# Packed tables, row squares added on GpSimd, and another order of weights and gates around attention in a decoder block on eight cores

## The chip, the cores and the metric

The kernel runs on the eight cores of one Trainium2 chip. Every core runs the same program on its own 64 of the 512 tokens, and no core waits for another. The metric is the device time of the slowest core in microseconds. Each core has TensorE (PE, and PEld for its weight loads), VectorE (DVE), ScalarE (ACT), GpSimd (POOL) and SyncE (SP), whose instructions here are only DMA issues. All transfers of a core share 16 DMA engines.

## The reference, cut to what matters

Everything is float32. `x` is 512 x 1024, `c` is one row of 1024.

```python
mod = silu(c) @ w_ada + b_ada                    # 6 rows of 1024: shift1, scale1, gate1, shift2, scale2, gate2
xn = rmsnorm(h, g_pre1) * (1 + scale1) + shift1
x_pool, q_lat, kv_lat, k_rope, gate_a, gate_b = split(xn @ w_in)      # 512 | 256 | 128 | 32 | 1024 | 1024
y_pool = multiscale_pool(x_pool, w_pool_group, pool_scale) @ w_pool_o # windows 2, 4, 8, 16
y_mla  = latent_attention(q_lat, kv_lat, k_rope, ...) @ w_mla_o       # 8 heads, causal, rotary keys shared
merged = sigmoid(gate_a) * y_pool + sigmoid(gate_b) * y_mla
h = h + gate1 * rmsnorm(merged @ w_out, g_post1)
xn2 = rmsnorm(h, g_pre2) * (1 + scale2) + shift2
q = (xn2 @ w_query).reshape(b, s, 8, 256)        # 8 retrieval heads
s1, s2 = q[..., :128] . sub_keys1, q[..., 128:] . sub_keys2   # 128 keys each, top 16 of each,
                                                 # top 16 of the 16 x 16 sums -> eidx, gate = softmax
act = xn2 . expert_u[eidx]                       # 128 experts for every token
y2 = sum(gate * gelu(act) * expert_v[eidx])
h = h + gate2 * rmsnorm(y2, g_post2)
```

## The kernel before, in words

A core needs the keys and values of all 512 tokens, so it loads the whole of `x` (`xa`, transposed, in two halves) beside its own window of 80 tokens (`xw`: 16 of the past and 64 of its own).

**The weight stream.** 50 blocks of 1 MB come through a ring of 8 slots, in the order of `STREAM`. Blocks are of two kinds. The 24 modulation blocks A0 to A23 hold `w_ada`; VectorE multiplies each with silu(c) in four instructions (`ada_block`, L544) and adds into `mod`, and TensorE later sums that over the partitions with a matrix of ones (`ada_sum_columns`, `ada_sum_rows`). The 26 blocks W0 to W25 are read by TensorE: W0, W1 for the pool channels, W2 to W9 for the gates (two blocks for one `gate_half`), W10, W11 for `w_pool_o`, W12, W13 for `w_mla_o`, W14 to W17 for `w_out`, W18 to W25 for the query. SP issues block number j of the stream only when block j - 8 has been read (L320: it waits on `s_ada` or `s_wused`), strictly in order, so one block that is read late holds all that stand behind it.

**Order of the work.** Every engine's program is written out by hand. First come the modulation columns of scale1 and shift1, in two halves of 512 rows. With each half ScalarE squares and scales `xa`, VectorE norms `xw`, and TensorE forms the latents of all 512 tokens (`latw` with `xa`, 128x160), those of q (128x64), and a bias row from shift1 (`shift_bc`, 128x160), each for four slices k of the input. The mean square of each of the 512 rows comes from 32 matmuls of one column (`row_squares`, 64 instructions in the trace, since a float32 matmul is two). Then follow the norms of the latents, q's way up (`wq`), the transposes of kv and key, the absorbed query (`wkT`), four score products with the softmax on VectorE and ScalarE, the context (bank 7), mixer A's band, group and gates in between, the merge, `w_out`, the second norm, and the query for the first pair of heads. From the first routing on, GpSimd gathers 64 times 128 rows of experts (1 MB, 8 KB a row) into 8 buffers; for each VectorE does one dot product (L779), ScalarE three small steps, TensorE two products (L802).

**Small tables.** After W1, SP issues 16 small tables (L328, L330) before it goes on with the stream, all on one semaphore, which VectorE waits for before the latents' norms.

Of the kernel before, what the change touches and what calls it, by code (L numbers as in the profile page):

```python
# [36 lines left out]
KH = 2  # L44
# [15 lines left out]
STREAM = [("A", i) for i in range(4)] + [("W", 0)] + [("A", i) for i in range(4, 8)] + [("W", 1)]  # L60
X_AFTER = (("A", 3), ("A", 5))
LAT_AFTER = (("W", 0), ("A", 7))
for _i in range(W_GATE, W_PO, 2):
    STREAM += [("W", _i), ("W", _i + 1), ("A", A_ROWS + _i - W_GATE), ("A", A_ROWS + _i - W_GATE + 1)]
# [13 lines left out]

LATE_ADA = (6, 9, 12, 15)
# [4 lines left out]
def build(nc, xa_in, xw_in, x_rows, c_col, b_ada, g_pre1, g_post1, g_pre2, g_post2, g_q, g_kv, wstream, lat_w, q_up,  # L84
          k_upT, v_up, w_group, pool_scale, keys, pool_band, rope_k, rope_q, ident_in, token_in, place_in, iota_in, fold_in,
          expert_uv, out):
    base = (nc.sbuf_base + 31) // 32 * 32
    ctx = ExitStack()
    with ctx:
# [3 lines left out]
        def at(name, kb, shape, dt=F32):  # L93
# [8 lines left out]
        wq = at("wq", 31.5, [P, 2, HEADS, P])  # L102
        sqx = at("sqx", 39.5, [P, ND, SEQ])
        pr = at("pr", 39.5, [P, PAIRS, SEQ])
        prT = at("prT", 47.5, [P, KCH, PAIRS, P])
        ctxT = at("ctxT", 55.5, [P, HEADS, TOK])
        qa = at("qa", 57.5, [P, HEADS, TOK])
        kvT = at("kvT", 59.5, [P, SEQ])
        krT = at("krT", 61.5, [P, SEQ])
        lat = at("lat", 63.5, [P, KCH, KVR])  # L110
        kvr = at("kvr", 66, [P, KCH, KV_LORA])
        kr4 = at("kr4", 68, [P, KCH, 4, ROPE])
        qh = at("qh", 70, [P, HEADS, TOK])
        wkT = at("wkT", 72, [NOPE, HEADS, KV_LORA])
        wv = at("wv", 76, [P, HEADS, VH])
        mask = at("mask", 78, [P, SEQ])
        kvbias = at("kvbias", 80, [P, KVR])
        xpool = at("xpool", 81, [WIN, HALF])
        band = at("band", 83, [WIN, POOL_G, TOK])
        wgr = at("wgr", 84, [P, POOL_G, P])  # L120
# [7 lines left out]
        rope_k_sb = at("rope_k_sb", 94.5, [P, 2, KCH, ROPE])  # L128
        rope_q_sb = at("rope_q_sb", 95.5, [P, TOK])
        gkv = at("gkv", 96, [P, KV_LORA])  # L130
# [4 lines left out]
        csm = at("csm", 100.5, [P, 2, ND])  # L135
        gcol = at("gcol", 100.5625, [P, ND])
        mcol = at("mcol", 100.59375, [P, 2, ND])
        gq = at("gq", 100.65625, [P, 2])
        psc = at("psc", 100.6875, [P, POOL_G])
# [6 lines left out]
        place = at("place", 100.9375, [P, 1])  # L146
        token = at("token", 55.5, [1, SEQ])
# [5 lines left out]
        gains = at("gains", 189, [1, 3, D])  # L153
        h = at("h", 201, [P, HALF])
        ident = at("ident", 205, [P, P])
        ones = at("ones", 205.5, [P, P])
        fold = at("fold", 206, [P, P])
        iota = at("iota", 206.5, [P, TOPK])
# [36 lines left out]
        s_gc = sem("gain_column_loaded")  # L195
# [4 lines left out]
        s_row = sem("rows_loaded")  # L200
        s_gains = sem("gains_loaded")
# [12 lines left out]
        s_sqx = sem("x_squared")  # L214
        s_rss = sem("row_squares_psum")
# [76 lines left out]
        TABLES = ((gq[:], g_q), (rope_k_sb[:], rope_k), (wq[:], q_up), (rope_q_sb[NOPE:P, :], rope_q),  # L292
                  (wkT[:], k_upT), (band[:], pool_band), (wgr[:], w_group), (psc[:], pool_scale), (wv[:], v_up),
                  (token[:], token_in), (place[:], place_in), (ident[:], ident_in), (fold[:], fold_in), (iota[:], iota_in))
        N_TAB = len(TABLES) + 1
# [16 lines left out]
        def _(sp):  # L312
            sp.dma_start(csm[:, 0, :], c_col).then_inc(s_c, 16)
            sp.dma_start(xw[:], xw_in).then_inc(s_xw, 16)
            for j, (kind, b) in enumerate(STREAM):
# [6 lines left out]
                for dst, src, after, loaded in ((xa, xa_in, X_AFTER, s_x), (latw, lat_w, LAT_AFTER, s_lat_w)):  # L322
                    if (kind, b) in after:
                        i = after.index((kind, b))
                        k = slice(4 * i, 4 * i + 4)
                        sp.dma_start(dst[:, k, :], src[:, k, :]).then_inc(loaded[i], 16)
                if (kind, b) == ("W", 1):
                    sp.dma_start(gkv[:], g_kv.to_broadcast([P, KV_LORA])).then_inc(s_tab, 16)  # L328
                    for dst, src in TABLES:
                        sp.dma_start(dst, src).then_inc(s_tab, 16)  # L330
                if (kind, b) == ("A", A_ROWS + 5):
                    for i, src in enumerate((g_post1, g_pre2, g_post2)):
                        sp.dma_start(gains[:, i, :], src).then_inc(s_gains, 16)
                    sp.dma_start(h[:], x_rows).then_inc(s_row, 16)
# [10 lines left out]
        def _(pool):  # L345
# [5 lines left out]
            for k in range(ND):  # L351
                pool.wait_ge(s_modc, 2 * (k // 4) + 2)
                nc.gpsimd.tensor_copy(shift_bc[:, k, :], mcol[:, 1, k:k + 1].to_broadcast([P, P])).then_inc(s_sbc, 1)  # L353
# [167 lines left out]
        def _(dve):  # L521
# [72 lines left out]
            for half in range(2):  # L594
                if half:
                    for i in range(4, 7):
                        ada_block(i)
# [89 lines left out]
            for i in range(16, A_LAST):  # L687
                ada_block(i)
# [454 lines left out]
```

## Time and profile before

| | |
|---|---|
| device time, median of 3 runs | 400.82 us (399.55 to 401.17) |
| profiled execution, slowest core | span 399.3 us (cores 392.3 to 399.3) |
| PE, DVE, ACT, POOL busy | 65%, 55%, 26%, 20% |
| DMA | 127.76 MB, mean 320 GB/s over the span |
| of it gathers of experts | 67.11 MB |
| the chain that ended last | DMA 42%, PE 31%, DVE 16% |

The profiled execution's time outside its span is not shown; the median of the runs is 1.5 us above the span. PE's 65% counts waiting matmuls in a pipeline and says little. Part 2 of the page shows DMA at 9 tenths or more in nearly all of its 40 slices, with one slice of 3 tenths at about 120 us.

### The profile page before, as it was taken

The page shows a single profiled execution, that of the slowest core. Times are in us where ns is not written, and L with a number is a line of the kernel's source. Part 1 is how long each engine was busy: PE and PEld are TensorE (multiplying, and loading weights), DVE is VectorE, ACT ScalarE, POOL GpSimd, SP SyncE. Part 2 cuts the span into 40 slices and gives each one's busy share as a digit, 9 for nine tenths or more (in the row PEclk, how much of TensorE's full clock was granted, in tenths as well). Part 3 has the DMA queues.
Part 4 walks back from the last instruction along what each step waited for, and adds up shares of the span by engine and source line. Part 5 has one row for each costly group of instructions (what it writes and reads, how often), then busy time and mean ns, then how long its engine had stood idle before and what let it go on. Part 6 is the DMA issues. An engine that isn't in the chain of part 4 may idle for free.

```text
span 399.3 us, 3107 instructions; the slowest of 8 cores (392.3 to 399.3 us)
## 1 busy us (share of the span) xinstructions
PE 261.5 (65%) x972; PEld 107.1 (27%) x972; DVE 218.3 (55%) x463; ACT 104.8 (26%) x290; POOL 81.1 (20%) x81
## 2 busy tenths in 40 slices
PE   2229969969999975788242755837565185666664
PEld 2229869435424321344000100101100020100011
DVE  0956331685729279243179966894346943344334
ACT  3040120200311221133214322253321443222324
POOL 5000001000000000004231633425323154322200
PEclk9999756969657999599655855567555576555556
DMA  7999989999993999999999999999999999999991
GB/s 185 324 335 341 314 227 328 337 351 346 339 349 121 361 310 332 349 341 348 340 346 344 332 312 346 345 341 346 335 346 338 336 307 345 343 341 341 346 359 74
DMA packets 20012, 127.76 MB, mean 320 GB/s; under 512 B 3078, under 2 KB 3926, under 8 KB 5018
## 3 DMA queue, kind: packets, MB, share of 16 engines
q0 software_dynamic: 9360, 67.11, 49.0%
q1 hardware_dynamic: 10344, 60.30, 45.4%
q10 hardware_dynamic: 292, 0.16, 0.1%
q8 instruction: 7, 0.11, 0.1%
q14 instruction: 9, 0.07, 0.1%
HBM read 127.30 MB, written 0.26 MB: 319 GB/s over the span
## 4 chain that ended last, share of the span: by engine, by line
DMA 42%; PE 31%; DVE 16%; ACT 4%; issue 3%; SPq 1%; POOL 1%; DVEq 0%; POOLq 0%
DMA raw<-in_expert_uv,eidx 32%; PE bank L802 24%; PE bank L853 7%; DMA latw<-in_lat_w 6%; DMA ring<-in_wstream 5%; DVE raw L779 4%; DVE mod L544 3%; POOL raw L364 1%; ACT wd L509 1%; SPq L320 1%; ACT wg L505 1%; ACT L487 1%; DVE cand L747 1%; DVE cand L750 1%; PE bank L975 1%
## 5 line engine op out<-in xcount | busy, mean ns | idle before, releaser
L802 PE MATMUL bank<-raw,wd 128*64 128x512 f32 x256 | 112.2, 992 | 88.1 <-ACT wd L509 87.8
L779 DVE SCALAR_TENSOR_TENSOR raw<-raw,xn2d 128x1024 f32<-128x1024 f32 x64 | 77.7, 1224 | 88.1 <-DMA raw<-in_expert_uv,eidx 87.9
L364 POOL DMA_INDIRECT raw<-in_expert_uv,eidx x63 | 71.6, 1136 | 236.5 <-DVE eidx L754 121.2
L544 DVE SCALAR_TENSOR_TENSOR mod<-ring,csm,mod 128x512 f32<-128x512 f32 x96 | 72.1, 751 | 21.4 <-DMA ring<-in_wstream 18.7
L802 PEld LDWEIGHTS bank<-raw,wd 128*64 128x64 f32 x256 | 19.9, 197 | 179.5 <-ACT wd L509 168.8
L501 ACT ACTIVATE gel<-actv 128x1 f32<-128x1 f32 x64 | 12.9, 201 | 134.5 <-DVE raw L779 134.5
L802 PE MATMUL bank<-ring,xw 128*64 128x512 f32 (+1 forms) x80 | 25.3, 694 | 0.7 <-DMA ring<-in_wstream 0.7
L509 ACT ACTIVATE wd<-fold,wg 128x64 f32<-128x64 f32 x64 | 22.2, 348 | 2.1
L505 ACT ACTIVATE wg<-gate,gel 128x1 f32<-128x1 f32 x64 | 18.8, 294 | 2.1
L802 PE MATMUL bank<-ones,mod 128*128 128x1 f32 x32 | 7.4, 354 | 15.1 <-DVE mod L544 15.1
L853 PE MATMUL bank<-latw,xa 128*128 128x160 f32 x64 | 14.2, 383 | 2.7 <-DMA latw<-in_lat_w 2.7
L802 PE MATMUL bank<-ring,xn2T 128*64 128x256 f32 x128 | 14.6, 382 | 0.0
L853 PEld LDWEIGHTS bank<-latw,xa 128*128 128x128 f32 x64 | 12.9, 258 | 2.8 <-DMA latw<-in_lat_w 2.8
L353 POOL COPY shift_bc<-mcol 128x128 f32<-128x128 f32 x8 | 2.0, 290 | 54.2 <-DVE mcol L561 54.2
L802 PEld LDWEIGHTS bank<-ring,xw 128*64 128x64 f32 (+1 forms) x80 | 7.7, 163 | 17.4 <-issue 17.4
L853 PEld LDWEIGHTS bank<-ones,sqx 128*128 128x128 f32 x64 | 11.4, 281 | 0.5 <-issue 0.5
L802 PEld LDWEIGHTS bank<-ones,mod 128*128 128x128 f32 x32 | 7.2, 329 | 15.5 <-DVE mod L544 15.5
L853 PE MATMUL bank<-ones,sqx 128*128 128x1 f32 x64 | 11.3, 313 | 0.0
L802 PEld LDWEIGHTS bank<-ring,xn2T 128*64 128x64 f32 x128 | 9.0, 139 | 5.6 <-issue 1.5
L393 ACT ACTIVATE sqx<-xa 128x512 f32<-128x512 f32 x8 | 4.4, 617 | 20.4 <-DMA xa<-in_xa 20.4
L398 ACT ACTIVATE xa<-xa,mcol 128x512 f32<-128x512 f32 x8 | 5.1, 708 | 15.0 <-DVE mcol L558 15.0
L802 PE MATMUL bank<-kvT,qa 128*128 128x512 f32 x8 | 8.3, 1142 | 0.7 <-ACT qa L428 0.7
(178 smaller groups left out, 248.0 us busy)
## 6 DMA issues: line engine op xcount, KB each, us to landing
ring<-in_wstream SPq DMA_DIRECT2D x50, 1024.0 KB, 17.5
xa<-in_xa SPq DMA_DIRECT2D x2, 1024.0 KB, 25.5
latw<-in_lat_w SPq DMA_DIRECT2D x2, 832.0 KB, 28.7
wq<-in_q_up SPq DMA_DIRECT2D x1, 1024.0 KB
key_sb<-in_keys SPq DMA_DIRECT2D x1, 1024.0 KB, 13.9
raw<-in_expert_uv,eidx POOLq DMA_INDIRECT x63, 19.7
xw<-in_xw SPq DMA_DIRECT2D x1, 320.0 KB, 4.7
wkT<-in_k_upT SPq DMA_DIRECT2D x1, 256.0 KB
```

What stands on the lines that cost most here:

```text
L320: sp.dma_start(ring[:, j % RING, :, :], wstream[j].rearrange("p (k n) -> p k n", k=4)).then_inc(s_ring[j % RING], 16)
L364: nc.gpsimd.indirect_dma_start(raw[:, n % NB].rearrange("p a d -> p (a d)"), None, expert_uv, index).then_inc(s_got[n % NB], 16)
L393: a.activation(sqx[:, k, :], xa[:, k, :], ACT.Square).then_inc(s_sqx, 1)
L398: a.activation(xa[:, k, :], xa[:, k, :], ACT.Copy, scale=mcol[:, 0, k:k + 1]).then_inc(s_xs, 1)
L487: a.activation(gexp[:, 1, :], gexp[:, 0, :], ACT.Exp).then_inc(s_ge, 1)
L501: a.activation(gel[:, col], actv[:, col], ACT.Gelu_apprx_tanh).then_inc(s_gelu, 1)
L505: a.activation(wg[:, col], gate[:, p % 2, k:k + 1], ACT.Copy, scale=gel[:, col]).then_inc(s_wg, 1)
L509: a.activation(wd[:, n % NWD, :], fold[:, 0:TOK], ACT.Copy, scale=wg[:, col]).then_inc(s_wd, 1)
L544: last = v.scalar_tensor_tensor(m, ring[:, ring_slot("A", i), k, :], csm[:, 1, 4 * kh + k:4 * kh + k + 1], m, ALU.mult, ALU.add)
L779: v.scalar_tensor_tensor(raw[:, n % NB, 0, :], raw[:, n % NB, 0, :], 1.0, xn2d[:].rearrange("p e n -> p (e n)"), ALU.mult, ALU.mult, accum ...
L802: return nc.tensor.matmul(o, l, r, start=bool(first), stop=bool(last))
L853: return nc.tensor.matmul(o, l, r, start=bool(clears), stop=bool(last), skip_group_check=True)
```

## The change

The small tables become one (`tab`, 128x3783), one of the identity, fold and iota (`keep`), and one row of positions and gains (`rows`); SP issues them with `wkT` after A7 instead of after W1. `c` and `g_pre1` are one transfer on ScalarE's queue. The stream has A0 to A7 first, then W0, W1, then A8 to A11 ahead of W2 to W5. GpSimd adds the squares of the eight slices up (`sqx`), so TensorE sums the rows with 4 matmuls instead of 32. On TensorE the q latents of the second half come behind that, the two pool halves go behind the latents, and three of the four gate halves behind the scores. The blocks A8 to A15 sit in other places of VectorE's program, A16 to A19 behind `h`'s update.

```diff
-STREAM = [("A", i) for i in range(4)] + [("W", 0)] + [("A", i) for i in range(4, 8)] + [("W", 1)]
+STREAM = [("A", i) for i in range(A_ROWS)] + [("W", 0), ("W", 1)]
-for _i in range(W_GATE, W_PO, 2):
-    STREAM += [("W", _i), ("W", _i + 1), ("A", A_ROWS + _i - W_GATE), ("A", A_ROWS + _i - W_GATE + 1)]
+STREAM += [("A", i) for i in range(A_ROWS, A_ROWS + 4)] + [("W", i) for i in range(W_GATE, W_GATE + 4)]
+for _i in range(4, 8, 2):
+    STREAM += [("A", A_ROWS + _i + _j) for _j in range(2)] + [("W", W_GATE + _i + _j) for _j in range(2)]
...
+                if (kind, b) == TABLES_AFTER:
+                    sp.dma_start(tab[:], tab_in).then_inc(s_tab, 16)
+                    sp.dma_start(wkT[:], k_upT).then_inc(s_wk, 16)
+                    sp.dma_start(keep[:], keep_in).then_inc(s_keep, 16)
+                    sp.dma_start(rows[:], row_in).then_inc(s_rows, 16)
...
+                    pool.wait_ge(s_sqx, k + 1)
+                    if k >= 2:
+                        pool.wait_ge(s_sqs, k - 1)
+                    nc.gpsimd.tensor_tensor(sqx[:, 0, :], sqx[:, 0, :], sqx[:, k, :], ALU.add).then_inc(s_sqs, 1)
...
-                row_squares(0)
-                row_squares(1)
+            pe.wait_ge(s_sqs, ND - 1)
+            for i in range(KCH):
+                last = matmul(bank[0][:, i:i + 1], sqx[:, 0, i * P:(i + 1) * P], ones[:, 0:1], True, True)
+            last.then_inc(s_rss, 1)
+            ada_sum_columns(3)
+            for k in range(4, 8):
+                q_latents(k)
+                kv_bias(k)
...
-            dve.wait_ge(s_bias_rows, 16)
-            ada_block(8)
-            ada_block(9)
-            dve.wait_ge(s_tab, 16 * N_TAB)
+            dve.wait_ge(s_tab, 16)
...
+            for p in range(3):
+                score_rope(p, True, False)
+            pe.wait_ge(s_qa, 1)
+            for p in range(3):
+                score_latent(p, False, True).then_inc(s_att, 1)
+            score_rope(3, True, False)
+            score_latent(3, False, True).then_inc(s_att, 1)
+            gate_half(0, 0)
...
+            gate_half(1, 0)
+            ada_sum_rows(0)
+            gate_half(1, 1)
```

SP's program, from the first block of the stream: before, the tables stand between W1 (the last `x1` row) and W2.

```order
11 L320 DMA ring<-in_wstream 128x2048
12 L328 DMA gkv<-in_g_kv 128x128
13 L330 DMA gq<-in_g_q 128x2
14 L330 DMA rope_k_sb<-in_rope_k 128x256
15 L330 DMA wq<-in_q_up 128x2048
16 L330 DMA rope_q_sb<-in_rope_q 64x64
```

After, they are four and stand behind A7.

```order
9 L321 DMA ring<-in_wstream 128x2048 x2
10 L331 DMA tab<-in_tab 128x3783
11 L332 DMA wkT<-in_k_upT 64x1024
12 L333 DMA keep<-in_keep 128x272
13 L334 DMA rows<-in_row 1x3584
14 L321 DMA ring<-in_wstream 128x2048 x12
```

So the small transfers go ahead of W0, and the stream follows them without a break in the program.

TensorE's program around the scores (`ring,xw 64x512` is a gate half, `ring,xw 80x512` a pool half, `kvT,qa` and `krT,qh` the scores). Before:

```order
37 L802 MATMUL bank<-ring,xw 64x512 x8
38 L802 MATMUL bank<-qlT,wq 128x64 x16
39 L802 MATMUL bank<-ring,xw 64x512 x8
40 L802 MATMUL bank<-mx,wgr 128x64 x4
41 L802 MATMUL bank<-qh,wkT 128x64 x8
42 L802 MATMUL bank<-kvT,qa 128x512
43 L802 MATMUL bank<-krT,qh 128x512
```

After:

```order
28 L811 MATMUL bank<-ring,xw 80x512 x4
29 L811 MATMUL bank<-qlT,tab 128x64 x16
30 L938 MATMUL bank<-keep,kvr 128x128 x4
31 L942 MATMUL bank<-keep,kr_62 128x128 x4
32 L811 MATMUL bank<-ring,xw 80x512 x4
33 L811 MATMUL bank<-qh,wkT 128x64 x8
34 L811 MATMUL bank<-rows,ones 128x512
35 L811 MATMUL bank<-krT,qh 128x512 x3
36 L811 MATMUL bank<-kvT,qa 128x512 x3
37 L811 MATMUL bank<-krT,qh 128x512
38 L811 MATMUL bank<-kvT,qa 128x512
39 L811 MATMUL bank<-ring,xw 64x512 x8
```

Before, three gate halves stand ahead of the scores and one behind; after, none stands ahead, and the first reader of W2 comes behind the last score.

## Rows read from the trace of the kernel before

**Rows 1.** Head of the page.

```profile
span 399.3 us, 3107 instructions; the slowest of 8 cores (392.3 to 399.3 us)
```

**Rows 2.** Stretches, core 6: length, busy of five engines, clock, DMA share, GB/s.

```profile
0.00:44.00 44.00, 22.17 (x107) 19.62 (x107) 23.06 (x37) 10.60 (x17) 6.63 (x12) 1.00 0.93 299
44.00:60.00 16.00, 12.66 (x67) 12.58 (x66) 4.34 (x8) 2.76 (x5) 0.00 (x0) 0.55 0.94 255
60.00:120.00 60.00, 54.98 (x214) 29.70 (x215) 31.49 (x61) 9.42 (x27) 1.00 (x4) 0.76 0.99 342
120.00:128.00 8.00, 7.39 (x32) 3.01 (x30) 7.67 (x16) 1.97 (x4) 0.00 (x0) 0.75 0.21 72
140.00:390.00 250.00, 148.98 (x496) 37.10 (x492) 143.74 (x330) 72.91 (x222) 73.45 (x65) 0.63 0.99 339
```

**Rows 3.** Packets, from the page.

```profile
DMA packets 20012, 127.76 MB, mean 320 GB/s; under 512 B 3078, under 2 KB 3926, under 8 KB 5018
```

**Rows 4.** SP's waits: us in total, times, longest.

```profile
SPq L320 <- PE bank L802: 89.5, 13, 20.1
```

**Rows 5.** Instructions of SP in order of time: start, us.

```profile
53.34 2.33 SPq L330 DMA_DIRECT2D iota<-in_iota  x1
55.71 18.96 SPq L320 DMA_DIRECT2D ring<-in_wstream  x8
```

**Rows 6.** The chain that ended last: start, us, what.

```profile
43.08 11.13 PE bank L853 x64
```

**Rows 7.** VectorE and TensorE, one modulation block and its columns.

```profile
42.02 3.11 DVE L544 SCALAR_TENSOR_TENSOR mod<-ring,csm,mod 128x512 f32<-128x512 f32 x4 [2.93 <-DMA ring<-in_wstream]
59.26 1.87 PE L802 MATMUL bank<-ones,mod 128*128 128x1 f32 x8 [3.34 <-DVE mod L544]
```

**Rows 8.** GpSimd, the longest memset.

```profile
2.63 3.52 POOL L348 MEMSET mod<- 128x4096 f32 x1
```

**Rows 9.** TensorE, pieces that stand ahead of the scores.

```profile
63.26 0.95 PE L853 MATMUL bank<-xw,latw 128*128 128x64 f32 x4
64.01 0.85 PE L802 MATMUL bank<-latw,shift_bc 128*128 128x160 f32 x2
...
66.39 0.55 PE L853 MATMUL bank<-xw,latw 128*128 128x64 f32 x4
66.78 0.49 PE L802 MATMUL bank<-latw,shift_bc 128*128 128x160 f32 x2
...
39.48 3.60 PE L802 MATMUL bank<-ring,xw 128*80 128x512 f32 x8
...
91.91 3.79 PE L802 MATMUL bank<-qlT,wq 128*128 128x64 f32 x32
...
83.86 1.06 PE L920 MATMUL bank<-ident,kr 128*128 128x128 f32 x4
...
101.05 2.00 PE L802 MATMUL bank<-qh,wkT 64*128 64x64 f32 x16
```

**Rows 10.** The stretch of the scores on core 6.

```profile
104.00:120.00 16.00, 16.00 (x18) 3.97 (x20) 6.07 (x10) 3.31 (x7) 0.00 (x0) 0.50 0.99 348
```

**Rows 11.** The same on core 5.

```profile
99.00:108.00 9.00, 8.72 (x18) 2.56 (x20) 6.15 (x10) 3.85 (x8) 0.00 (x0) 1.00 0.99 344
```

**Rows 12.** Pieces that stand behind the scores.

```profile
119.76 5.74 PE L802 MATMUL bank<-ring,xw 128*64 128x512 f32 x16
...
96.43 3.65 PE L802 MATMUL bank<-ring,xw 128*64 128x512 f32 x16 [0.74 <-DMA ring<-in_wstream]
...
125.43 1.97 PE L952 MATMUL bank<-ident,pr 128*128 128x128 f32 x16
128.27 3.67 PE L802 MATMUL bank<-prT,kvr 128*128 128x512 f32 x8 [0.87 <-DVE prT L673]
...
100.02 1.11 PE L802 MATMUL bank<-mx,wgr 128*128 128x64 f32 x8
...
131.98 0.60 ACT L438 ACTIVATE ctxT<-bank 128x512 f32<-128x512 f32 x1 [4.39 <-PE bank L802]
```

More of the change, by code:

```diff
@@ L686, in _ @@
             v.tensor_tensor(sg[:, 0, :], sg[:, 0, :], sg[:, 1, :], ALU.add).then_inc(s_mg, 1)
[L687 to L688 removed]
+            ada_rows(SHIFT2)
             dve.wait_ge(s_mod, 2)
@@ L700, in _ @@
             v.tensor_tensor(h[:], h[:], xn2[:], ALU.add).then_inc(s_h1, 1)
+            for i in range(16, A_LAST):
+                ada_block(i)
             dve.wait_ge(s_h1, 1)
@@ new lines, in latents, with q_latents @@
+            def latents(k):
+                pe.wait_ge(s_xs, k + 1)
+                for i in range(KCH):
+                    last = beside(bank[2 + i][:, 0:KVR], xa[:, k, i * P:(i + 1) * P], latw[:, k, 0:KVR], k == 0, k == ND - 1)
+                    if k == ND - 1:
+                        last.then_inc(s_kvp, 1)
+            def q_latents(k):
+                pe.wait_ge(s_xn, k + 1)
+                for i in range(2):
+                    last = beside(bank[2 + i][:, Q_AT:Q_AT + TOK], latw[:, k, KVR + i * P:KVR + (i + 1) * P],
+                                  xw[:, k, PAST:WIN], False, k == ND - 1)
+                if k == ND - 1:
+                    last.then_inc(s_qp, 1)
@@ new lines, in kv_bias @@
+            def kv_bias(k):
+                pe.wait_ge(s_sbc, k + 1)
+                last = matmul(bank[1][:, 0:KVR], shift_bc[:, k, :], latw[:, k, 0:KVR], k == 0, k == ND - 1)
+                if k == ND - 1:
+                    last.then_inc(s_kvb, 1)
+            ada_sum_columns(0)
+            ada_sum_columns(1)
+            pe.wait_ge(s_lat_w[0], 16)
+            for k in range(4):
+                latents(k)
+                q_latents(k)
+                kv_bias(k)
+            ada_sum_columns(2)
@@ L958, in _ @@
             last.then_inc(s_ctxp, 1)
+            pe.wait_ge(s_mx, 1)
+            for g in range(POOL_G):
+                last = matmul(bank[6][:, (POOL_G + g) * TOK:(POOL_G + g + 1) * TOK], wgr[:, g, :], mx[:, g, :], True, True)
+            last.then_inc(s_yp, 1)
             pe.wait_ge(s_ctx, 1)
@@ L1116, in own @@
         pos = first + np.arange(P) % TOK
+        mixed = {
+            **tables, "band": np.pad(band(first), ((0, P - WIN), (0, 0), (0, 0))),
+            "rope_q": np.pad(np.concatenate([cos[mine].T, sin[mine].T]), ((NOPE, 0), (0, 0))),
+            "place": pos[:, None].astype(f),
+        }
         return {
```

342 lines of the change are left out of this document (161 added, 181 removed).

## The prediction

> **What bounds the kernel now.** I read the head of the page first: the slowest core takes 399.3 us, the fastest 392.3 [rows 1]. Then I cut the slowest core's span into stretches [rows 2], which is the view that decides. The reader is to see DMA share 0.99 and 339 to 342 GB/s in 60 to 120 and in 140 to 390: the core is bound by what it loads, 127.76 MB [rows 3]. Transfers fall short in two places only. In 44 to 60 it is 255 GB/s, in 120 to 128 it is 72 GB/s. Against 342 these cost 16 x (1 - 255/342) = 4.1 us and 8 x (1 - 72/342) = 6.3 us. Nothing that an engine saves counts unless it shortens one of these two, or opens another.
>
> The first dip is the 16 small tables. SP leaves them at 55.7 us [rows 5], the share stays at 0.94 while the bytes fall, and the page counts 3078 packets under 512 B [rows 3]. The chain of waits runs through TensorE's 11.13 us of one-column products at that time [rows 6]. The second dip is attention. SP's own waits are led by TensorE, 89.5 us in 13 waits, the longest 20.1 [rows 4]: all blocks that fit the eight slots have landed, and the next slot is freed by the gate half that stands behind the scores and ends at 125.5 [rows 12].
>
> **The yardstick.** Call T the time at which the stream would have landed W13 (block 29 of the order, counted from 0, in both kernels) and goes on with W14. In before the stream starts again at about 127.5, after the gate half of 119.8 to 125.5. From there everything is the same work: 399.3 - 127.5 = 271.8 us. So the span after is T + 271.8, as long as DMA is saturated behind T. It is: the second norm waits for A19, which lands some 25 us after T, and the first gather follows about as far ahead of the last blocks A20 to A23 as before.
>
> **T if nothing stalls.** Bytes through W7 are 22 blocks of 1.05 MB, `xw` 0.33, `xa` 2.10, `latw` 1.70, and 2.35 of tables: 29.55 MB. By 44 us 44 x 0.299 = 13.2 are in [rows 2], the other 16.4 take 48 us at 0.342, so W7 lands at 91.8. Eight more blocks and `h` take 25.4 us: T = 117.2. The tables gain 0.07 MB of padding, 0.2 us. That is the bound on the gain: 10.3 us.
>
> **Packing, and order of the stream.** The 4.1 us come back, I take all of it; the bounds are 0 (if the dip were HBM's and not the small packets') and 4.1. Issue time on SP is hidden by transfers already queued.
>
> **When TensorE reaches the scores.** Each step goes by rows, and where the clock decides I give both ends.
> - A7 is now the 12.5th MB; at 0.299 that is 41.9 us, and a block is usable some 2.6 us behind its bytes (A6, at 11.7 MB, was used at 42.0 [rows 7]): 44.5. VectorE 3.1, its columns 1.9 [rows 7]: 49.6.
> - Row squares: 64 instructions in 11.13 us become 8, some 1.4 us, in the wait for A7. GpSimd's seven adds of 128x512 are not in the trace. Lower bound: its memset does 4096 columns in 3.52 us [rows 8], so 0.44 us; upper: four times VectorE's 0.78 for a two-input instruction of this size [rows 7], 3.1. I take 1.2. The last four start at about 36.3, when `xa`'s second half lands, and end at 41; by the upper bound at 49, 1.3 us late.
> - q latents and bias of four slices: 0.95 + 0.85 each at half clock, 0.55 + 0.49 at full [rows 9]: 4.2 to 7.2, I take 6.2, as before had the clock at half from 45.5 to 66 (0.55 mean in 44 to 60 [rows 2]): 56.4 with the start.
> - q's copy, square and sum: 1.6, to 58.0. Pool half 3.6 to 61.6. q's way up 3.79 to 65.4. Two groups of transposes, 1.06 each at half, 1.9 in all: 67.3. Second pool half 3.6 to 7.2, I take 5.4: 72.7. Absorbed query 2.0: 74.7 [rows 9]. Positions, one 512-column product, 1.0 to 2.1: S = 76.3.
> VectorE's side is shorter (latents' rows, norms, 5 us from 56.6), because A8 and A9 are out of its way.
>
> **From the scores to T.** In before the eight products took 16 us of an unbroken stretch at granted clock 0.50 on core 6 [rows 10], and 8.5 us at 1.00 on core 5 [rows 11], 1.2 against 2.4 GHz. In before a clock drop came right behind small products and a wait for ScalarE. The new order has two such places, q's way up with the transposes, and the absorbed query with positions. The metric is the slowest of eight cores, so I take half clock: scores 16.1 to 92.4, then gate half (0,0) 5.74 [rows 12]. It ends at T1 = 98.1.
>
> T1 is what the stream waits for. The eight slots then hold W2 to W5, A12, A13, W6, W7, and W2 is read by nobody before T1; the modulation blocks behind it cannot help, since SP's issues are in order. DMA is idle from 91.8 to 98. After T1: transposes 2.0, band 1.1, gate half 3.7, context 3.7, group 1.1, two copies on ScalarE 1.5, heads' output 0.7, gate half 3.7 [rows 12], where the copies and the output are my estimates from rows of that size: 17.5 us, then A13 and W6, W7 are read, and W11 to W13 may go out, 9.2 us at 3.07 a block plus 0.8 to start. T = 98.1 + 27.5 = 125.6. In those 27.5 us DMA could move nine blocks and moves eight.
>
> **The sum.** 125.6 + 271.8 = 397.4, against 399.3: 1.9 us less. Of the 10.3 us that were open, the hole ahead of T1 and its echo at W11 take 8.4. The median of the runs lies 1.5 us above the profiled span; I add 0.4 because a core other than 6 can now be last, its own T later. Forecast: 399.3 us. By GpSimd's bounds 399.3 to 400.6, by the clock's before the scores (S from 73.4 to 79) 396.4 to 402. Of a time the measurement tells about 0.5% from no change, 398.8 to 402.8 here.
>
> **Rivals.**
> 1. *The clock holds, and the stall is gone.* With full clock throughout, S = 73.4, scores 8.5, gate half 3.65: T1 = 85.6, 6 us ahead of W7's landing. Then T = 117.2 and the span 389.0; core 5, which lost little in before, sets 390 to 392, so about 393 us as a time. For: cores that kept their clock in before lost nothing at attention [rows 11], and the scores now stand right behind a 512-column stretch. Against: it needs all eight cores.
> 2. *The clock stays at half from the q latents to the gates: slower.* Place: the first gate half. Latents end at 57.5, pool halves 7.2 each, transposes 2.2, positions 2.1: S = 83.6, and T1 = 105.4. T = 132.9, span 404.7, time 406. It is slower than before from T1 = 102 on (T above 129.8). For: before, half clock lasted 20 us at a stretch, through 16 us of dense scores. Against: gate halves in before brought it back each time, and the pool halves are as dense.
> 3. *GpSimd's adds slow VectorE down.* If the seven adds doubled the three modulation blocks beside them (A5 to A7, 3.1 us each [rows 7]), A7 is done up to 5.3 us later, and T1 and T by as much: 402.7 span, 404 as a time. In before GpSimd had nothing but 2 us of copies there, so nothing speaks for or against.
>
> The Trainium skill speaks against that edit: GPSIMD Engine Reference, "Performance versus the Vector engine", has GpSimd about twice as slow as VectorE in an elementwise two-input operation, and its Specifications say that the two share SBUF ports, with contention where VectorE's instruction has two SBUF inputs, as a modulation block has. By the page's 4497 ns for 2048 columns one add would be an estimated 1.1 us and the sum above the same; by its contention rule rival 3 would be the outcome. No row of before shows an add on GpSimd.
>
> **How the numbers follow.** The forecast's case (half clock in the scores on the last core, hole moved to 92 to 98) has 0.50; its own range is 396.5 to 402.5, of which 0.17 lies below 398.8, 0.25 within, 0.08 above 402.8 or close to it. Rival 1 has 0.27, all faster. Rival 2 has 0.17, all slower. Rival 3 has 0.06, split. So faster 0.44, same 0.28, slower 0.28. The range for 8 times in 10 takes rival 1 whole and goes into rival 2: 391.5 to 405.
>
> **What would show it.** In the stretches of the changed kernel: 44 to 60 back at 330 to 342 GB/s (packing right), packets under 512 B down by a thousand or more. TensorE's scores starting at 73 to 79 instead of 103.7. Clock in the scores 0.50 and a hole of about 6 us that begins near 92 and ends when the first gate half does, with a short one at about 116: forecast. No hole, DMA at 0.99 from 60 to the end: rival 1. A VectorE instruction of a modulation block at over 1 us while GpSimd adds: rival 3. I am wrong altogether if DMA's rate behind T differs from 339 GB/s, if the gathers start so early or late that they leave holes of their own, or if A7 is used later than 48.

## The result, and where the time went

The changed kernel takes 396.01 us (395.70 to 396.52, 4 runs) against 400.46 us (399.55 to 401.17, 4 runs) for the kernel before: ratio 0.9883, interval 0.9856 to 0.9911, some 4.5 us less. In two later series it had ratios of 0.9899 and 0.9924. The forecast was 399.3 us. Times in this document are medians of all executions of a kernel; the ratios and their intervals leave out the slow ones, in which one half of the chip took some per cent longer at a lower clock.

The head of the page after, with its count of packets:

```profile
span 393.9 us, 2996 instructions; the slowest of 8 cores (391.3 to 393.9 us)
...
DMA packets 18389, 127.81 MB, mean 324 GB/s; under 512 B 2179, under 2 KB 2563, under 8 KB 3395
```

The stretches of its slowest core, core 0, answer to [rows 2] (the columns are the same):

```profile
0.00:44.00 44.00, 21.46 (x109) 21.13 (x110) 24.11 (x38) 13.17 (x21) 16.19 (x19) 0.97 0.94 304
44.00:60.00 16.00, 14.30 (x70) 11.19 (x69) 9.74 (x32) 2.70 (x13) 1.00 (x4) 0.71 1.00 332
60.00:120.00 60.00, 53.81 (x230) 24.12 (x228) 38.91 (x61) 11.64 (x23) 0.00 (x0) 0.90 1.00 339
120.00:128.00 8.00, 5.17 (x24) 2.03 (x24) 2.05 (x4) 0.32 (x1) 0.00 (x0) 1.00 0.97 343
140.00:380.00 240.00, 135.44 (x438) 33.23 (x438) 138.79 (x321) 69.07 (x213) 73.02 (x65) 0.61 0.99 337
380.00:394.00 14.00, 6.73 (x16) 1.31 (x14) 4.64 (x10) 4.97 (x14) 0.00 (x0) 0.62 0.22 79
```

Read the last column against [rows 2]. Both dips are gone: 44 to 60 went from 255 to 332 GB/s, 120 to 128 from 72 to 343. No hole has opened at 92. Bytes worth 10 us have come forward, and yet the span is only 5.4 us shorter. That is the question of this study.

This sets the slowest core of one execution against the slowest of another, and core 6 of before is an extreme: over its eight cores the rate in 44 to 60 was 253 to 313 GB/s, mean 286, and three of them (1, 2 and 5) had no hole at attention. On the mean of the eight cores the profiled span went from 395.0 to 392.8. In the two later series, with more executions, the mean over the cores fell by 3.2 and 2.6 us and the slowest core by 4.1 and 3.3: most of the gain is common to all cores, and the rest is that the slowest now lies nearer to the others.

TensorE around the scores shows why there is no hole at 92 (start, us, what; core 0 of after):

```profile
66.78 3.60 PE L811 MATMUL bank<-ring,xw 128*80 128x512 f32 x8
70.30 2.00 PE L811 MATMUL bank<-qh,wkT 64*128 64x64 f32 x16
72.23 1.12 PE L811 MATMUL bank<-rows,ones 1*128 1x512 f32 x2
73.28 3.40 PE L811 MATMUL bank<-krT,qh 64*128 64x512 f32 x6
76.61 5.49 PE L811 MATMUL bank<-kvT,qa 128*128 128x512 f32 x6
82.03 1.22 PE L811 MATMUL bank<-krT,qh 64*128 64x512 f32 x2
83.17 1.12 PE L811 MATMUL bank<-kvT,qa 128*128 128x512 f32 x2
84.23 3.65 PE L811 MATMUL bank<-ring,xw 128*64 128x512 f32 x16
```

A pair of instructions takes 1.12 us at a granted clock of 1.00 (2.4 GHz) and 2.07 at 0.50 (1.2 GHz), as on core 6 of before:

```profile
103.73 2.07 PE L802 MATMUL bank<-kvT,qa 128*128 128x512 f32 x2 [0.69 <-ACT qa L428]
```

On core 0 of after the scores start at 73.3 and take 10.9 us: half clock in the middle, full clock again before they end. The first gate half ends at T1 = 87.9, on the other seven cores between 84.1 and 88.2, while the bytes of W7 are in at 92.7. So the stream does not stand still ahead of T: the bytes through W13 are in at T = 118.0.

Behind T the two kernels differ, which the prediction had ruled out. VectorE of after, core 0:

```profile
138.91 0.16 DVE L702 RECIPROCAL stat<-stat 128x1 f32<-128x1 f32 x1 [11.38 <-ACT stat L467]
139.11 0.75 DVE L543 SCALAR_TENSOR_TENSOR xn<-bank,stat,mod 128x512 f32<-128x512 f32 x1
139.90 0.69 DVE L707 TENSOR_TENSOR h<-h,xn 128x512 f32<-128x512 f32 x1
140.51 12.56 DVE L555 SCALAR_TENSOR_TENSOR mod<-ring,csm,mod 128x512 f32<-128x512 f32 x16
157.18 0.69 DVE L581 COPY mod<-bank 128x512 f32<-128x512 f32 x1 [4.12 <-PE bank L811]
```

VectorE is idle for 11.38 us ahead of the reciprocal, and then the blocks A16 to A19 (12.56 us) stand between `h` and scale2, on the chain to the first gather. The first gather of after goes out at 179.1 on core 0. Over the eight cores it is 177.0 to 181.8, mean 179.4; in before it was 176.7 to 183.6, mean 179.0. The stream is ahead by up to 9.5 us (T = 118.0 against 127.5 on core 6 of before; on the mean of the cores by some 4), the gathers are not, and what is left of the stream does not always bridge the gap. Core 2 of after shows it:

```profile
175.00:180.00 5.00, 4.04 (x42) 2.49 (x38) 4.69 (x20) 2.65 (x5) 0.00 (x0) 1.00 1.02 320
180.00:185.00 5.00, 4.04 (x41) 2.48 (x38) 1.95 (x7) 1.16 (x3) 2.56 (x3) 1.00 0.79 251
```

### The profile page after: what moved, and what is told of

It is laid out like the page before. It is cut to its first block, busy times and chain, and to the rows that moved or that the text cites. A ratio compares the mean times of both kernels' runs of the same rounds, so it can differ in the third digit from the quotient of the medians.

```text
span 393.9 us, 2996 instructions; the slowest of 8 cores (391.3 to 393.9 us)
## 1 busy us (share of the span) xinstructions
PE 244.6 (62%) x916; PEld 95.6 (24%) x916; DVE 219.3 (56%) x463; ACT 104.6 (27%) x290; POOL 90.2 (23%) x88
## 4 chain that ended last, share of the span: by engine, by line
DMA 50%; PE 22%; DVE 14%; issue 5%; ACT 4%; POOL 2%; SPq 2%; DVEq 0%; POOLq 0%
DMA raw<-in_expert_uv,eidx 33%; PE bank L811 20%; DMA ring<-in_wstream 17%; DVE raw L788 3%; DVE mod L555 2%; POOL raw L375 2%; SPq L321 1%; ACT wd L520 1%; ACT wg L516 1%; ACT L498 1%; PE bank L852 1%; DVE cand L756 1%; DVE cand L759 1%; ACT junk L458 1%; DVE picks L761 1%
## 5 line engine op out<-in xcount | busy, mean ns | idle before, releaser
L555 DVE SCALAR_TENSOR_TENSOR mod<-ring,csm,mod 128x512 f32<-128x512 f32 x96 | 73.1, 762 | 6.8 <-DMA ring<-in_wstream 2.9
L811 PEld LDWEIGHTS bank<-raw,wd 128*64 128x64 f32 x256 | 19.8, 197 | 176.7 <-ACT wd L520 167.6
L811 PE MATMUL bank<-ring,xw 128*64 128x512 f32 (+1 forms) x80 | 26.3, 681 | 2.9 <-DMA ring<-in_wstream 2.9
L520 ACT ACTIVATE wd<-keep,wg 128x64 f32<-128x64 f32 x64 | 22.3, 348 | 2.1
L361 POOL TENSOR_TENSOR sqx<-sqx 128x512 f32<-128x512 f32 x7 | 9.6, 1370 | 25.4 <-ACT sqx L404 24.6
L811 PE MATMUL bank<-rows,ones 1*64 1x512 f32 (+1 forms) x14 | 6.1, 883 | 11.2 <-issue 11.2
L811 PE MATMUL bank<-ones,mod 128*128 128x1 f32 x32 | 5.7, 300 | 10.7 <-DVE mod L555 10.7
L811 PE MATMUL bank<-sqw,ones 128*128 128x80 f32 x16 | 3.7, 424 | 11.0 <-ACT sqw L397 11.0
L811 PE MATMUL bank<-ring,mT 128*64 128x512 f32 x32 | 7.3, 598 | 2.4 <-DMA ring<-in_wstream 1.7
L811 PEld LDWEIGHTS bank<-ones,mod 128*128 128x128 f32 x32 | 5.5, 260 | 11.1 <-DVE mod L555 11.1
L719 DVE MAX8 top_v<-sc 128x8 f32<-128x128 f32 x8 | 1.9, 284 | 9.7 <-ACT sc L493 9.7
```

The costliest lines, as they stand in the source:

```text
L361: nc.gpsimd.tensor_tensor(sqx[:, 0, :], sqx[:, 0, :], sqx[:, k, :], ALU.add).then_inc(s_sqs, 1)
L520: a.activation(wd[:, n % NWD, :], fold[:, 0:TOK], ACT.Copy, scale=wg[:, col]).then_inc(s_wd, 1)
L555: last = v.scalar_tensor_tensor(m, ring[:, ring_slot("A", i), k, :], csm[:, 2, 4 * kh + k:4 * kh + k + 1], m, ALU.mult, ALU.add)
L811: return nc.tensor.matmul(o, l, r, start=bool(first), stop=bool(last))
```

## The experiments

Twelve runs were made, in three series, each with the kernel before on the same chip; three of them repeat a kernel. The ratio is to the kernel before.

**Yardsticks.** The changed kernel itself ran in two of the series.

> The changed kernel itself, timed beside the parts. Ratio to before 0.988 by the measurement so far; any theory expects 0.985 to 0.991. It is the reference for the other runs of this series.

Measured: 396.91 us, ratio 0.9899 (0.9876 to 0.9922).

> The changed kernel once more, as a yardstick for the three kernels run beside it. All theories: 396 to 397.5 us, ratio to before 0.988 to 0.990. The first gather near 179 us, DMA share below 0.95 somewhere in 180 to 190 on most cores.

Measured: 397.81 us, ratio 0.9924 (0.9895 to 0.9953). That is 0.3 us and 0.002 above what was expected. On six of its cores the share in 180 to 185 is at or below 0.91. The gain holds; by the three series it is between 3 and 5 us.

### What the row squares are worth

The changed kernel without GpSimd's adds:

```diff
-                    nc.gpsimd.tensor_tensor(sqx[:, 0, :], sqx[:, 0, :], sqx[:, k, :], ALU.add).then_inc(s_sqs, 1)
...
-                last = matmul(bank[0][:, i:i + 1], sqx[:, 0, i * P:(i + 1) * P], ones[:, 0:1], True, True)
+                for k in range(ND):
+                    last = matmul(bank[0][:, i:i + 1], sqx[:, k, i * P:(i + 1) * P], ones[:, 0:1], k == 0, k == ND - 1)
```

> The changed kernel with the row squares as 32 one-column matmuls on TensorE again (behind the latents of the second half), no adds on GpSimd. Theory R (DMA binds, TensorE's early part has slack until the first gate half must free W2): the scores start some 6 to 11 us later, the first gate half then ends at 94 to 99 instead of 88, a hole in DMA of 2 to 7 us opens at 92, and the first gather is issued later than the stream ends; time 3 to 8 us above the changed kernel. Rival (slack everywhere): under 1 us. Rival (GpSimd's adds disturb VectorE): up to 1 us faster.

Measured: 402.11 us, ratio 1.0008 (0.9994 to 1.0022). The whole gain is lost, 5.2 us beside the changed kernel of that series. TensorE, core 5:

```profile
44.89 9.24 PE L803 MATMUL bank<-ones,sqx 128*128 128x1 f32 x64
...
73.22 3.60 PE L803 MATMUL bank<-ring,xw 128*80 128x512 f32 x8
...
90.72 3.65 PE L803 MATMUL bank<-ring,xw 128*64 128x512 f32 x16
```

and the stretches of the same core, with DMA share and GB/s at the end:

```profile
76.00:82.00 6.00, 6.00 (x24) 3.19 (x23) 5.74 (x8) 1.88 (x2) 0.00 (x0) 0.87 0.56 180
82.00:104.00 22.00, 22.00 (x76) 9.02 (x76) 14.58 (x26) 4.79 (x11) 0.00 (x0) 0.86 0.98 304
```

9.2 us of one-column products make the second pool half end at 76.8 instead of 70.3, and the first gate half at 94.4 instead of 87.9. On this core the hole is at 76 to 82 and not at 92 (five of the other cores have a smaller one between 93 and 98 as well): block 17 of the order can only be issued when W1, block 9, has been read, and the second pool half is what reads W1. Whether this hole is the cause was tested by moving that pool half up, in the same kernel:

```diff
             pool_half(0)
+            pool_half(1)
...
-            pool_half(1)
```

> The kernel whose row squares are summed by TensorE alone (it ran at 402.1 us, a loss of the whole gain), with the second pool half moved directly behind the first, ahead of q's way up and the transposes. In that kernel DMA fell to 180 GB/s in 76 to 82, where the second pool half ended at 76.8. Theory A, the stream waited for W1: block 17 of the order cannot go out before W1 is read, and it was read 6 us later than in the changed kernel. Then that hole is gone here, W1 being read near 73, the first gate half still ends near 94, and the time falls to 398.5 to 400.5. Theory B, the loss came through the late first gate half (T1 94.3 instead of 87.9) alone: the hole only moves to 92 to 95, and the time stays at 401 to 402.5.

Measured: 402.53 us, ratio 1.0039 (1.0019 to 1.0058). The trace is of its fastest execution, 399.20 us. Core 6 of it:

```profile
60.00:82.00 22.00, 21.32 (x99) 14.41 (x98) 12.20 (x30) 5.22 (x16) 0.00 (x0) 0.81 0.99 334
82.00:94.00 12.00, 12.00 (x24) 3.98 (x24) 11.54 (x17) 2.29 (x6) 0.00 (x0) 0.73 0.95 316
94.00:98.00 4.00, 4.00 (x30) 2.52 (x26) 3.67 (x12) 2.70 (x7) 0.00 (x0) 1.00 0.12 51
```

The hole at 76 to 82 is gone, as theory A said, and the time is not better, as theory B said. The hole has moved behind W7's landing; the first gate half ends at 95.9 here, on the other cores at 90.8 to 94.0. So the loss stays when the wait for W1 is gone: a late first gate half goes with the whole loss, and W1 was a second wait in its shadow. That the loss lies in the stream ahead of T, and not in TensorE's later work behind it, follows from the kernel without GpSimd's adds: its W13 came some 6.5 us later than in the changed kernel (mean of the cores), and behind that byte it needed 274.3 us, no more than the changed kernel (275.4). My hope for theory A was wrong.

### What the packing is worth

Packed tables put into the kernel before, at their old place in the stream:

```diff
-                    sp.dma_start(gkv[:], g_kv.to_broadcast([P, KV_LORA])).then_inc(s_tab, 16)
-                    for dst, src in TABLES:
-                        sp.dma_start(dst, src).then_inc(s_tab, 16)
+                    sp.dma_start(tab[:], tab_in).then_inc(s_tab, 16)
+                    sp.dma_start(wkT[:], k_upT).then_inc(s_tab, 16)
+                    sp.dma_start(keep[:], keep_in).then_inc(s_tab, 16)
```

> The kernel before with the packed tables alone (same place behind W1, same stream, same programs otherwise). Theory P: the stretch 44 to 60 us is back at 330 GB/s or more, everything behind comes up to 4 us earlier, and the time falls by 1 to 4 us, less than the whole dip where the attention stall (in the kernel before it begins when the ring is full) takes some of it again. If packing were the whole change: ratio 0.988 as for the changed kernel. Rival Q: no change from before.

Measured: 400.85 us, ratio 0.9995 (0.9976 to 1.0014). Its slowest core, core 1:

```profile
44.00:60.00 16.00, 12.66 (x75) 12.58 (x75) 6.30 (x13) 2.76 (x5) 0.37 (x2) 0.61 1.00 321
...
104.00:116.00 12.00, 12.00 (x14) 2.79 (x14) 4.22 (x7) 2.34 (x6) 0.00 (x0) 0.50 1.00 343
116.00:128.00 12.00, 10.54 (x40) 4.39 (x36) 10.37 (x20) 2.35 (x5) 0.00 (x0) 0.87 0.62 194
```

The dip of 44 to 60 is back at 321, worth 16 x (66/342) = 3.1 us between the two slowest cores; on the mean of the eight cores it went from 286 to 319, 1.5 us. The 1 to 4 us that theory P expected did not come, rival Q held: by the interval it is anything from 1.0 us less to 0.6 us more. The stream comes to the hole of attention earlier and waits there for the same scores, at clock 0.50 for most of them on seven of the eight cores. The other way round, the changed kernel with its tables in 16 pieces again:

```diff
-                    sp.dma_start(tab[:], tab_in).then_inc(s_tab, 16)
+                    for part in parts[:-2] + [slice(parts[-2].start, parts[-1].stop)]:
+                        sp.dma_start(tab[:, part], tab_in[:, part]).then_inc(s_tab, 16)
...
```

> The changed kernel with its three packed tables moved in 16 pieces as before (same bytes, same place behind A7). Theory P (small packets cost DMA time that nothing gives back): between 40 and 60 us the rate falls to some 255 to 300 GB/s, all bytes behind are 2 to 4 us late, time 2 to 4 us above the changed kernel. Rival Q (the dip of before was HBM's, or is absorbed by slack further on): under 1 us.

Measured: 397.69 us, ratio 0.9914 (0.9894 to 0.9934), 0.8 us above the changed kernel of that series, which the intervals do not tell from nothing; theory P had 2 to 4. In 44 to 60 its core 6 moves 290 GB/s, some 2 us of bytes, as do three more cores (286 to 294); the other four move 317 to 320. Where the dip is and what it costs in bytes is shown, its worth in time is not settled between 0 and 2 us.

### What the first gate half and the clock are worth

The changed kernel with all score products done twice, the first pass overwritten:

```diff
+            pe.wait_ge(s_qa, 1)
+            for p in range(PAIRS):
+                score_rope(p, True, False)
+                score_latent(p, False, True)
...
```

> The changed kernel with all eight score products done twice, the first pass overwritten by the second, so that the first gate half ends later and nothing else is touched. In the changed kernel it ends at 84 to 88 on the eight cores while W7 lands at 92.7. Theory (the prediction's yardstick: the stream stands still from W7's landing to the end of the first gate half, and again at W11 to W13): with full clock the half ends near 96.4, the hole is 92.7 to 97 and W13 lands at 124 to 126 instead of 118.0; with half clock in part of the scores it ends at 100 to 104 and W13 lands at 128 to 131. Time 400 to 405 us, 4 to 9 above the changed kernel. Rival: the ring's slack and later waits swallow it, 396 to 398 us.

Measured: 409.68 us, ratio 1.0187 (1.0156 to 1.0218). Spans and mean clock of two of its cores:

```profile
core 1: 392.0 us, clock 0.737
...
core 7: 407.9 us, clock 0.678
```

Core 7 in stretches:

```profile
72.00:88.00 16.00, 16.00 (x19) 4.08 (x18) 5.08 (x7) 1.60 (x2) 0.00 (x0) 0.56 0.99 344
88.00:94.00 6.00, 6.00 (x8) 1.90 (x8) 0.00 (x0) 0.00 (x0) 0.00 (x0) 0.50 0.68 236
94.00:104.00 10.00, 10.00 (x27) 3.11 (x26) 7.64 (x16) 3.60 (x9) 0.00 (x0) 0.81 0.00 0
```

and core 1:

```profile
72.00:88.00 16.00, 16.00 (x37) 5.13 (x38) 7.95 (x12) 2.02 (x5) 0.00 (x0) 1.00 1.00 346
88.00:94.00 6.00, 6.00 (x42) 3.69 (x40) 4.92 (x14) 2.77 (x7) 0.00 (x0) 1.00 0.89 307
```

This one run holds both cases of the prediction. Core 1 kept full clock, its first gate half ended at 90.7, there were only short holes (307 GB/s in 88 to 94), its bytes through W13 were in at 118.1, and it is done at 392.0. On the seven others the clock was 0.50 for over 20 us, the half ended at 101 to 104, DMA moved nothing for up to 10 us, and they needed 402.5 to 407.9. With T = T1 + 27.5 and 275.9 us behind it, core 7 (T1 = 103.9) comes to 407.3, and the seven cores together to 1.2 us more than measured on the mean, at most 3.9 on one. So the mechanism of my forecast is real and its 27.5 us about right; with the forecast's own 271.8 behind T core 7 would come to 403.2, which is 4.7 too low. The changed kernel did not enter this case in any of its three profiled executions. The time lies above my 400 to 405, and not through the clock: the half ended at 101 to 104, as I had expected for half clock, but W13 landed at up to 133.6 (I had said 128 to 131), and my range fits the prediction's 271.8 us behind it, where these seven cores needed 270.7 to 274.4 and the slowest the most.

The other half of the edit, three gate halves ahead of the scores again:

```diff
+            gate_half(0, 0)
+            gate_half(0, 1)
+            gate_half(1, 0)
             for p in range(3):
                 score_rope(p, True, False)
...
```

> The changed kernel with three of the four gate halves ahead of the scores again, as before, all else as changed. Theory: gate half (1,0) needs W7, which is usable at about 95.3, so the scores start near 99 instead of 73, the softmax ends 20 us later, A12 (behind it in VectorE's program) is read near 115 and holds block 26 of the order, so DMA idles for 5 to 10 us somewhere in 105 to 118: 401 to 406 us, the whole gain lost. Rival: the order of the gates is worth little because A8 to A11 and the early W blocks are read early anyway: within 1.5 us of the changed kernel, 396 to 398. On the clock: if scores behind long 512-column stretches are what kept half clock through the scores of before, the granted clock is 0.50 for 15 us or more in them on some of the cores here; if it was chance by chip, it is back within 7 us on all.

Measured: 418.21 us, ratio 1.0411 (1.0367 to 1.0455). VectorE and SP of its core 2, then the stretch:

```profile
107.74 0.70 DVE L669 TENSOR_TENSOR bank<-bank,mask 128x512 f32<-128x512 f32 x1 [28.80 <-PE bank L811]
...
118.16 3.11 DVE L555 SCALAR_TENSOR_TENSOR mod<-ring,csm,mod 128x512 f32<-128x512 f32 x4
...
121.30 8.09 SPq L321 DMA_DIRECT2D ring<-in_wstream  x4
...
108.00:120.00 12.00, 11.96 (x53) 5.67 (x52) 10.75 (x22) 4.79 (x11) 0.00 (x0) 1.00 0.01 3
```

The chain is the one expected (A12 stands behind the softmax, and SP issues its next block in the very moment it has been read, 121.3), but I had put A12 at 115 and the hole at 5 to 10 us; it is 15 or more, and the loss three times what I said (418.21 against 401 to 406). VectorE waited 28.8 us for the scores. The new weight order needs the new place of the gates: with the old place it is worse than the kernel before. The other half, the new place with the old order, was not run. On the clock: the scores stand right behind a 512-column gate half here and run at full clock on all eight cores. So long 512-column work ahead of the scores does not by itself keep the clock at half, as one theory of this run had it. It does not speak against the prediction's own reason, a drop behind small products and a wait for ScalarE: in before these stand directly ahead of the scores (103.73 above, and `qh,wkT` at 101.05 in [rows 9]), and here they do not. Behind them the granted clock fell here too, at 70.2 to 75.9, and it was back at 1.00 before the scores began.

The kernel before, with half of its score products (its output leaves the rotary part of the scores out):

```diff
-                matmul(bank[2 + p][:], qa[:, 2 * p:2 * p + 2, :], kvT[:], True, False)
-                matmul(bank[2 + p][:], qh[NOPE:P, 2 * p:2 * p + 2, :], krT[NOPE:P, :], False, True).then_inc(s_att, 1)
+                matmul(bank[2 + p][:], qa[:, 2 * p:2 * p + 2, :], kvT[:], True, True).then_inc(s_att, 1)
```

> The kernel before without the rotary half of the score products (four of the eight; the output leaves the rotary part of the scores out). Theory: the hole of attention (120 to 128 on core 6) is set by the scores' end, so 4 us of products less at full clock and 8 at half take 4 to 6 us off the slowest core and nearly nothing from cores that had no hole: 395.5 to 397.5 us, ratio 0.985 to 0.992. Rival: something else behind the scores, the softmax or mixer A's group, holds the gate half: ratio 0.997 to 1.0.

Measured: 398.70 us, ratio 0.9919 (0.9888 to 0.9949). Core 7:

```profile
44.00:60.00 16.00, 12.66 (x62) 12.57 (x61) 3.24 (x6) 2.77 (x5) 0.00 (x0) 0.51 0.93 272
...
120.00:128.00 8.00, 7.31 (x47) 2.48 (x48) 1.17 (x3) 2.97 (x4) 0.00 (x0) 1.00 1.01 350
```

The attention hole is gone and the first dip still there, and the kernel gains 3.6 us. The ratio is where I expected it, at its upper end; the time is above the 395.5 to 397.5 that I gave. So the hole at 120 to 128 was set by the scores. Taken away alone it brings 3.6 us on the slowest core (1.4 on the mean of the cores), where the change brought 3.5 to 4.8 in the three series. That suggests that it was most of the gain; the two need not add up.

### What stands behind T

The changed kernel with A16 and A17 ahead of the first norm behind `w_out`:

```diff
             dve.wait_ge(s_mod, 2)
+            ada_block(16)
+            ada_block(17)
...
-            for i in range(16, A_LAST):
-                ada_block(i)
+            ada_block(18)
+            ada_block(19)
```

> The changed kernel with the modulation blocks A16 and A17 ahead of VectorE's reciprocal for the first norm behind w_out, A18 and A19 behind h's update as before. Theory: VectorE is idle for 11.38 us ahead of that reciprocal while A16 is usable at about 136.8 and A17 at 139.8, and the 12.56 us of blocks behind h stand on the chain to the first gather. With two blocks ahead the norm comes 4 us later (143), but the last block ends near 150.7 instead of 153.1, so the first gather goes out 2 to 2.5 us earlier (176.7 instead of 179.1), the dip of DMA in 180 to 190 gets smaller, and the time falls by 0.5 to 1.5 us against the changed kernel. Rival, the chain there is not what sets the end: the first gather moves and the time stays within 0.4 us. Second rival: A17 lands late and the norm with it, the first gather is later, time up by about 1 us.

Measured: 396.44 us, ratio 0.9911 (0.9880 to 0.9943), beside 397.81 for the changed kernel. And on top of it the row of gains for scale2 multiplied out ahead of the wait for A19:

```diff
-                pe.wait_ge(s_ada, A_ROWS + 4 * (n + 1))
+                if n != 2:
+                    pe.wait_ge(s_ada, A_ROWS + 4 * (n + 1))
...
+                if n == 2:
+                    pe.wait_ge(s_ada, A_ROWS + 4 * (n + 1))
```

> The same as the kernel with A16 and A17 ahead of the norm, and besides TensorE multiplies out the row of gains for scale2 (1.97 us in the changed kernel at 153.2) before it waits for A19. Theory: the first gather goes out another 2.0 us earlier, at 174.7, 4.4 us ahead of the changed kernel, which is before the stream has landed its last block (about 182), so the dip in 180 to 190 is gone; time 1 to 2.5 us below the changed kernel. Rival, HBM already has all it can take there: same time as the changed kernel within 0.4 us.

> The changed kernel with A16 and A17 ahead of the norm and the gains' row multiplied out before the wait for A19, once more for its interval against the kernel before: 395 to 396.5 us, ratio 0.984 to 0.990. If its 1.8 us over the changed kernel in the call before were chance between runs, 396.5 to 397.5.

Measured: 395.99 us, ratio 0.9878 (0.9850 to 0.9906), beside the same 397.81; and again 396.70 us, ratio 0.9863 (0.9833 to 0.9893). The second ratio is where I expected it if the gain is real, the second time is in the range that I gave to chance; the kernel before was itself 1 us slower in that series, so the ratio is the better guide, but no changed kernel ran beside it. VectorE of the first of them, core 0:

```profile
137.28 6.26 DVE L555 SCALAR_TENSOR_TENSOR mod<-ring,csm,mod 128x512 f32<-128x512 f32 x8 [9.68 <-DMA ring<-in_wstream]
143.58 0.16 DVE L704 RECIPROCAL stat<-stat 128x1 f32<-128x1 f32 x1
...
145.17 6.26 DVE L555 SCALAR_TENSOR_TENSOR mod<-ring,csm,mod 128x512 f32<-128x512 f32 x8
153.60 0.69 DVE L581 COPY mod<-bank 128x512 f32<-128x512 f32 x1 [2.17 <-PE bank L813]
```

and its core 7 where core 2 of the changed kernel had fallen to 251:

```profile
180.00:185.00 5.00, 3.66 (x30) 1.88 (x26) 0.00 (x0) 1.11 (x3) 3.92 (x5) 0.81 0.99 334
```

The copy of scale2 starts at 153.6 instead of 157.2. The first gather goes out at 174.9 on the mean of the cores, against 181.3 in the changed kernel of that series, and 180 to 190 runs at 340 to 351 GB/s on all eight cores, where it had 265 to 345. All five runs (395.45 to 396.08) lie below all six of the changed kernel beside them (396.53 to 398.50). So in this series the late gathers cost 1 to 2 us, and the chain from A16 to A19 made them late. Of the two steps, the first alone brought 1.4 us by medians; the second adds 0.4, too little to be told apart. This is the fastest version here by medians, 1.2 to 1.4% below the kernel before; its intervals overlap with those of the changed kernel, so the step is shown by the one series in which both ran.

The slowest execution of the repeat, 400.98 us, is the one that was profiled, and it shows the forecast's case arising by itself, with the changed kernel's program up to T. On cores 4 to 7 the granted clock was 0.81 in place of 1.00 from about 44 us, the first gate half ended at 90.3 to 94.2, DMA had holes of 5 to 8 us in all between 91 and 128, and these cores took 394.3 to 399.2 us. On the four others it ended at 84.8 to 87.8, and they took 391.7 to 393.5.

## Why the prediction was right and where it was wrong

- **The time.** 396.0 lies in the range of 391.5 to 405, but just outside the 396.5 to 402.5 that I gave to the forecast's own case. The stream came as in rival 1, to which I had given 0.27, without a hole ahead of T. But neither its condition held, since the clock was at half for 6.8 us in the scores of every core, nor its price of about 393 us.
- **The bound.** Two dips of DMA, 4.1 and 6.3 us, and nothing else: both are gone in after. Right for core 6, from which it was read; the other cores of before had less to gain.
- **Packing.** Bytes came back as said, 255 to 332 GB/s. Packets under 512 B fell by 899 and not by a thousand. That this alone would be worth nothing while the scores hold the stream follows from the prediction's own yardstick, and the run showed it; as a part of the gain it is not settled.
- **To the scores.** A7's columns end at 49.35 (said: 49.6), scores start at 73.3 (said: 76.3, bounds 73.4 to 79), and on the eight cores at 69.5 to 73.5, so mostly below the lower bound. That bound was a slip: the prediction's own steps at full clock (4.2 for the latents, 3.6 for the second pool half, 1.1 for the positions, the transposes at 1.2) add up to about 71. The q latents had their full clock longer than I took (4.5 us in all, said 6.2), and so had the second pool half (3.6, said 5.4); the first pool half had half clock (6.4, said 3.6).
- **GpSimd's adds.** Taken as 1.2 us, measured 1.37 on the mean of seven (9.6 us in all), the last ends at 42.1. Hidden, as said. Rival 3 is there in small. The block A3, beside the first adds, took 3.99 us against 3.12 for the one ahead of it (core 0 of after):

```profile
19.63 3.12 DVE L555 SCALAR_TENSOR_TENSOR mod<-ring,csm,mod 128x512 f32<-128x512 f32 x4
22.86 3.99 DVE L555 SCALAR_TENSOR_TENSOR mod<-ring,csm,mod 128x512 f32<-128x512 f32 x4
```

One of its four instructions took 1.64 us in place of 0.75, the sign that the prediction had named for this rival, and all eight cores have such an instruction. In the kernel without the adds the same block took 3.10. It delayed nothing that counted. The Trainium skill, GPSIMD Engine Reference, "Performance versus the Vector engine", leads to the estimated 1.1 us of the prediction, a fifth too low by this trace. The contention that the Specifications of the same page of the Trainium skill name agrees with those 0.87 us on A3.
- **The clock in the scores: the first step that failed.** I took 16.1 us of scores at half clock on the slowest core, T1 = 98.1 and a hole from 91.8. The scores took 10.9 us, the clock was back at 82.3, T1 was 87.9. The hole did not exist and T was 118.0 instead of 125.6. The unstalled 117.2 was right to 0.8 us.
- **The 271.8 us behind T: the second step that failed.** After needs 275.9 on core 0, and 274.5 to 276.0 on all cores. There are two parts to it. I read the figure from core 6 of before, which had stood still with its stream while its engines went on, and so found its work prepared; the cores of before that had no hole (1, 2 and 5) need 273.4 to 276.0, mean 274.4, from the same byte on. That is 2.6 of the 4.1 us. The other 1.5 (1.0 by the mean of the cores of after, 275.4) are within the spread of those three cores and so not told from it by this comparison. But there is a reason for them: it was not "the same work", since A16 to A19 had moved behind `h`, onto the chain to the first gather. The description of the change named that move and I never priced it. That the late gathers cost 1 to 2 us is what the last experiments show. The prediction had gathers that start late among the things that would make it wrong.
- **How the errors met.** T came 7.6 us earlier, the rest took 4.1 us longer: 397.4 - 7.6 + 4.1 = 393.9. The 1.9 us that I put on top of the span are 2.1 to the median, and 1.8 in the profiled execution itself. That the forecast came within 3.3 us is in part luck: the two errors have opposite signs, and the first alone would have left it 7.6 too high.

What stays open: why the granted clock came back within 7 us in the changed kernel, and stayed at half for the whole of the scores on core 6 of before and for over 20 us with the scores doubled. The 512-column work ahead of them does not do it alone, as the run with the gates ahead shows. So it is not shown which part of the change, if any, brought the short drop. It was 6.8 us long on all eight cores in each of the three profiled executions of the changed kernel; in before the scores were at half clock throughout or nearly so on five of eight cores, and not at all on three.

## What to carry to other kernels

In a stream through a ring, look for the one reader that frees the next slot and ask how much slack it has; a gain ahead of it can be swallowed if it is late (packing: 1.5 to 3.1 us of bytes, no time that could be told from nothing), and a loss can be nearly free while it is early (small tables: up to 2 us of bytes, 0.8 us). When a stall goes, everything behind it comes forward only if its own chain does: follow that chain to the next consumer of the resource, here the first gather, before taking "the rest is the same work". A figure for "the rest" read from the slowest core carries that core's own slack: read it from all cores.

## What the hardware showed that I had not expected

- The granted clock of TensorE fell to 0.50 at the same place on all eight cores of after, up to 2.1 us into the scores, behind q's way up and the absorbed query. It was back at 1.00 after 6.8 us on all eight, at 76.8 to 82.3, and stayed there beyond 104. Core 7 in 70 to 82 and 82 to 92:

```profile
core 7: us, PE busy (x) PEld busy (x) DVE busy (x) ACT busy (x) POOL busy (x), PEclk, DMA share, GB/s
70.00:82.00 12.00, 12.00 (x20) 3.93 (x21) 9.25 (x14) 3.32 (x7) 0.00 (x0) 0.72 1.00 342
82.00:92.00 10.00, 10.00 (x57) 4.89 (x54) 8.23 (x17) 3.19 (x7) 0.00 (x0) 1.00 1.00 337
```

- The same program on the same chip in the same run can keep the clock on one core and lose it on seven for over 20 us of dense products (1.00 against 0.56 in 72 to 88), and the core that kept it finished 10 to 16 us ahead.
- A VectorE instruction of a modulation block (two inputs from SBUF, 0.75 us alone) that began while GpSimd was adding took 1.64 us, and such an add 1.53 us against 1.26 alone; on core 0 of after this is the instruction at 25.21.
